# Retention's values and gates: seven half-size products over half of the input features

## The chip, the cores and the metric

The kernel runs on one core of a Trainium2 chip. Its time is the device time of one execution in microseconds (us); lower is better. Engines are named as the profile names them: PE multiplies matrices (PEld is its weight load), DVE and ACT are the vector and the scalar engine, POOL is GpSimd, SP only issues transfers here. PE writes to PSUM, eight "banks" of 128 x 512 fp32; everything else lies in SBUF.

## The reference

Two transformer stacks follow each other on 512 tokens of 1024 features. The change touches one part, retention, in the second block:

```python
def retention(h, w_in, w_out):
    H, dk, dv, C = RET_HEADS, RET_QK_DIM, RET_V_DIM, CHUNK      # 4, 256, 512, 64
    proj = h @ w_in                                             # 512 x 1024 by 1024 x 6144
    q = proj[..., :D_MODEL].reshape(B, S, H, dk)
    k = proj[..., D_MODEL:2 * D_MODEL].reshape(B, S, H, dk)
    v = proj[..., 2 * D_MODEL:4 * D_MODEL].reshape(B, S, H, dv)
    g = proj[..., 4 * D_MODEL:]
...
    y = ((y - mu) * lax.rsqrt(var + EPS)).reshape(B, S, H * dv).astype(h.dtype)
    return (jax.nn.silu(g) * y) @ w_out                         # 512 x 2048 by 2048 x 1024
```

For each head there are so five products with weights: queries, keys, values, gates, and the head's share of the output.

## The kernel before

**Precision.** Every fp32 operand is split in a high and a low part (`w_hi`, `w_lo`, `h_hi`, `h_lo`), and each product is made by three matmuls: high by high, high by low, low by high. For a weight, ACT copies the raw fp32 values to `w_hi` and POOL subtracts, `w_lo = w_raw - w_hi`, in four quarters.

**Units.** Weights come in units of 128 x 2048 values, in a fixed list (`plan`). Unit n lies in slot n % 2 of `w_raw`, `w_hi` and `w_lo`. So ACT may write the high part of unit n only when PE has finished unit n - 2 (`act_split` waits for `blocks_done`), POOL follows ACT, and PE waits for the quarters that it needs (`pe_weights`). SP loads the raw values ahead, when the slot's low part has been made.

**A head of retention** (`step`) is software-pipelined by one head: with the queries, keys, values and gates of head h, PE works on the scores, the values' sum, the transposes and the output of head h - 1. The order on PE is scores, queries, values' sum, keys, transposes, values in two halves of the input features (`v0`, `v1`), gates likewise (`g0`, `g1`), output. Queries, keys, each half of the values and each half of the gates are one unit and 48 matmuls of 512 columns.

**Seven products.** The outputs of heads 0 and 1 are made by a Strassen-Winograd scheme: instead of eight quarter products, seven (P1 to P7) of 12 matmuls, on sums of quarters. DVE makes the sums of the activations (`feature_sums`) and of the weights (`out_weight_sums`: four sums of 128 x 1024 from the two raw units `o0`, `o1`), which form two further units, `c` and `d`, without a load. DVE adds each product to the residual (`add_products`); the last add is "kept" to the last rows. Heads 2 and 3 have plain outputs (`held`, `last_output`). The products of one output stand in four pairs of banks.

Names of the tiles in the profile: `w_raw`, `w_hi`, `w_lo` are the slots; `act_hi`, `act_lo` the turned head output and the sums; `split_hi`, `split_lo` the values in two parts (`rv_hi`, `rv_lo`); `tokbuf` and `work` hold tables and scratch (the weight sums are written to both); `x_residual` is the residual.

## Time and profile before

| | |
|---|---|
| median of 3 runs | 2454.49 us (2453.12 to 2454.64) |
| profiled execution | 2452.95 us; span 2451.2 us, granted PE clock 0.999 |
| busy share | PE 99%, DVE 63%, POOL 51%, ACT 41% |
| one head of retention with a seven-product output | 97.3 us on PE (head 1 in the program: from 1762.79 to 1860.07 us of the span) |

The span is the time from the first to the last instruction in the profile; the profiled execution took 1.75 us more than it. A row of a timeline gives the start, the duration, the engine, the line, the operation with out<-in, and how many such instructions it joins; in brackets the idle time ahead of it and what ended it.

### The profile page before, as it was taken

What the parts mean: (1) busy time and instruction counts of PE and PEld (TensorE: products, weight loads), DVE (VectorE), ACT (ScalarE), POOL (GpSimd) and SP (SyncE); (2) the same over time, 40 slices, a digit from 0 to 9 for tenths busy, and PEclk for the clock granted to TensorE, in tenths of its full rate; (3) what the DMA queues carried; (4) which work ended last, traced back from release to release, by engine and by line L of the source; (5) the groups of instructions that cost most, each with busy time, mean ns of one, the idle gap of its engine ahead of it and who ended that gap; (6) DMA issues with size and microseconds to landing.
All of it is one profiled execution on the core that took longest, in us unless ns stands there. A gap on an engine that the chain in (4) does not pass through costs nothing.

```text
span 2451.2 us, 31979 instructions
## 1 busy us (share of the span) xinstructions
PE 2436.9 (99%) x11921; PEld 2027.5 (83%) x11921; DVE 1537.4 (63%) x2027; ACT 997.6 (41%) x1360; POOL 1261.7 (51%) x895
## 2 busy tenths in 40 slices
PE   9999999999999999999999999999999999999998
PEld 8778888888888888888888888888888888888887
DVE  6657777886585777784334566666246543466667
ACT  4445444444565444444324333333233323433332
POOL 4224555654333555554323666665446543566664
PEclk9999999999999999999999999999999999999999
DMA  6212333332222233333221333333322222333222
GB/s 184 67 52 91 103 103 103 103 118 83 76 69 87 86 103 103 103 103 104 69 69 52 120 103 103 103 104 112 103 69 86 86 86 86 95 103 103 96 98 82
DMA packets 173704, 230.94 MB, mean 94 GB/s; under 512 B 11670, under 2 KB 128540, under 8 KB 173468
## 3 DMA queue, kind: packets, MB, share of 16 engines
q1 hardware_dynamic: 173596, 229.44, 28.4%
q8 instruction: 75, 1.23, 0.2%
q14 instruction: 33, 0.27, 0.0%
HBM read 227.32 MB, written 2.10 MB: 94 GB/s over the span
## 4 chain that ended last, share of the span: by engine, by line
PE 66%; issue 19%; POOL 12%; DVE 2%; ACT 0%; DMA 0%; POOLq 0%; SPq 0%; DVEq 0%; ACTq 0%
POOL w_lo L780 12%; PE banks L884 11%; PE banks L886 11%; PE banks L885 11%; PE banks L1683 6%; PE banks L1681 6%; PE banks L1682 6%; PE banks L895 1%; PE banks L897 1%; PE banks L896 1%; PE banks L1167 1%; PE banks L1188 1%; PE banks L1136 1%; PE banks L1123 1%; PE banks L1142 1%
## 5 line engine op out<-in xcount | busy, mean ns | idle before, releaser
L780 POOL TENSOR_TENSOR w_lo<-w_raw,w_hi 128x512 fp32r<-128x512 f32 (+1 forms) x820 | 1177.2, 1468 | 1170.2 <-ACT w_hi L1979 1153.2
L884 PE MATMUL banks<-h_hi,w_hi 128*128 128x512 f32 x1448 | 567.3, 392 | 0.3 <-POOL w_lo L780 0.3
L1979 ACT ACTIVATE w_hi<-w_raw 128x2048 fp32r<-128x2048 f32 x204 | 390.3, 1913 | 428.5 <-PE banks L886 174.3
L886 PE MATMUL banks<-h_hi,w_lo 128*128 128x512 f32 x1448 | 563.6, 389 | 0.0
L885 PE MATMUL banks<-h_lo,w_hi 128*128 128x512 f32 x1448 | 563.4, 389 | 0.0
L884 PEld LDWEIGHTS banks<-h_hi,w_hi 128*128 128x128 f32 x1448 | 271.8, 188 | 61.8 <-issue 4.2
L885 PEld LDWEIGHTS banks<-h_lo,w_hi 128*128 128x128 f32 x1448 | 271.9, 188 | 57.2 <-issue 1.2
L886 PEld LDWEIGHTS banks<-h_hi,w_lo 128*128 128x128 f32 x1448 | 271.8, 188 | 56.6
L3098 DVE TENSOR_TENSOR work<-banks,work 128x512 f32<-128x512 f32 x44 | 30.4, 690 | 191.7 <-PE banks L886 191.7
L1681 PE MATMUL banks<-w_hi,act_hi 128*128 128x512 f32 x352 | 136.9, 389 | 0.0
L1682 PE MATMUL banks<-w_lo,act_hi 128*128 128x512 f32 x352 | 136.9, 389 | 0.0
L1683 PE MATMUL banks<-w_hi,act_lo 128*128 128x512 f32 x352 | 136.9, 389 | 0.0
L3140 DVE TENSOR_TENSOR work<-work,banks 128x1024 f32<-128x1024 f32 x80 | 97.7, 1221 | 18.7 <-PE banks L1683 9.9
L2283 ACT ACTIVATE act_hi<-work 128x1280 fp32r<-128x1280 f32 x26 | 33.2, 1277 | 184.0 <-DVE work L3007 184.0
L1681 PE MATMUL banks<-split_hi,act_hi 128*128 128x512 f32 x264 | 102.7, 389 | 0.0
L1682 PE MATMUL banks<-split_lo,act_hi 128*128 128x512 f32 x264 | 102.7, 389 | 0.0
L1683 PE MATMUL banks<-split_hi,act_lo 128*128 128x512 f32 x264 | 102.7, 389 | 0.0
L2701 DVE CUSTOM_DVE_ANT_0 work<-banks,consts 128x128 f32<-128x128 f32 (+3 forms) x128 | 57.4, 488 | 70.9 <-PE banks L1178 25.7
L3022 DVE TENSOR_TENSOR split_lo<-tokbuf,split_hi 128x1536 fp32r<-128x1536 f32 x26 | 46.9, 1802 | 85.1 <-ACT split_hi L2291 85.1
L1814 PE MATMUL banks<-w_hi,h_hi 128*128 128x512 f32 x256 | 99.9, 390 | 0.0
L1816 PE MATMUL banks<-w_hi,h_lo 128*128 128x512 f32 x256 | 99.6, 389 | 0.0
L1815 PE MATMUL banks<-w_lo,h_hi 128*128 128x512 f32 x256 | 99.6, 389 | 0.0
(351 smaller groups left out, 4754.1 us busy)
## 6 DMA issues: line engine op xcount, KB each, us to landing
w_raw<-in_ffn_w_in SPq DMA_DIRECT2D x44, 1024.0 KB, 5.1
w_raw<-in_ffn_w_up SPq DMA_DIRECT2D x32, 1024.0 KB, 5.3
w_raw<-in_ffn_w_down SPq DMA_DIRECT2D x52, 512.0 KB, 4.5
w_raw<-in_ret_w_in SPq DMA_DIRECT2D x24, 1024.0 KB, 5.2
w_raw<-in_ffn_w_out SPq DMA_DIRECT2D x36, 512.0 KB, 4.3
w_raw<-in_diff_w_qkv SPq DMA_DIRECT2D x12, 1024.0 KB, 5.1
w_raw<-in_fox_w_in SPq DMA_DIRECT2D x12, 1024.0 KB, 5.2
w_raw<-in_ret_w_out SPq DMA_DIRECT2D x8, 1024.0 KB, 5.0
```

The lines of the kernel that those rows point to most:

```text
L780: nc.gpsimd.tensor_tensor(m.w_lo[:, sl, at], m.w_raw[:, sl, at], m.w_hi[:, sl, at].bitcast(F32), ALU.subtract)\
L884: mm(out, hi, x[0][:, k, :], start=k == 0, stop=False)
L885: mm(out, hi, x[1][:, k, :], start=False, stop=False)
L886: last = mm(out, lo, x[0][:, k, :], start=False, stop=k == kc - 1)
L1681: mm(out, hi, w[0], start=begin, stop=False)
L1682: mm(out, hi, w[1], start=False, stop=False)
L1683: last = mm(out, lo, w[0], start=False, stop=end)
L1814: mm(out, hi, w[0][:, k, :], start=part == 0 and k == 0, stop=False)
L1815: mm(out, hi, w[1][:, k, :], start=False, stop=False)
L1816: last = mm(out, lo, w[0][:, k, :], start=False, stop=part == 1 and k == 3)
L1979: m.nc.scalar.activation(m.w_hi[:, sl, 0:width], m.w_raw[:, sl, 0:width], ACT.Copy).then_inc(m.sem("w_hi_ready"), 1)
L3140: v.tensor_tensor(out, out, bank, ALU.add).then_inc(s(f"{t}_evicted"), 1)
```

## The change

The first half of the input features of values and gates is no longer multiplied plainly. For each head, the second half (`v1`, `g1`; the new `second_rows`) stays plain and is computed first; the first half of both together is one 512 x 512 by 512 x 1024 product, made by the seven products of 12 matmuls (`values_and_gates`, through `seven`). Its weight quarters are those of `v0` and `g0`, with two units of sums, `e` and `f`. The products P2, P3 and P4 are accumulated onto the plain halves that stand in the banks; the others are added by DVE (`make_values_and_gates`).

The output of head h - 1 (heads 0 and 1) moves from the end of the head to between `v1` and `g1`. Because the plain values then hold four banks, the products of the output now alternate between two pairs of banks.

```diff
-OUT_BANKS = {OUT_P1: 2, OUT_P2: 4, OUT_P5: 6, OUT_P3: 0, OUT_P6: 2, OUT_P4: 4, OUT_P7: 6}
+OUT_BANKS = {P1: 2, P2: 4, P3: 2, P5: 4, P6: 2, P4: 4, P7: 2}
+SEVEN = (P1, P2, P3, P5, P6, P4, P7)
+GATE_BANKS = {P1: GATES_LAST, P2: VALUES_FIRST, P3: GATES_FIRST, P5: GATES_LAST, P6: VALUES_FIRST, P4: VALUES_LAST, P7: VALUES_FIRST}
...
+    for h in range(RH):
+        if h:
+            scores(h - 1)
+            features(h, "q", 0), features(h, "q", 1)
+            values(h - 1)
+        features(h, "k", 0), features(h, "k", 1)
+        if h:
+            turn(h - 1)
+        second_rows(h, "v")
+        if ("o", h - 1) in GROUPS:
+            produced_output(h - 1)
+        second_rows(h, "g")
+        values_and_gates(h)
...
+    def second_rows(h, x):
...
+            for k in range(4):
+                if n == 0:
+                    pe_weights(m, pe, [name], None, k + 1)
+                hi, lo = (a[:, 4 + k, t * P:(t + 1) * P] for a in x_h)
+                out = b[bank + t % 2][:, :]
+                mm(out, hi, w[0][:, k, :], start=k == 0, stop=False)
+                mm(out, hi, w[1][:, k, :], start=False, stop=False)
+                last = mm(out, lo, w[0][:, k, :], start=False, stop=k == 3 and bank == GATES_LAST)
...
+    def produced_output(head):
...
+            elif product == P3:
+                wait("kept", GROUPS.index(group) + 1)
+                wait("added", base + out_added(P1))
+                wait("o_sums_lo", 2 * head + 2)
+            elif product != P2:
+                wait("added", base + out_added({P5: P2, P6: P3, P4: P5, P7: P6}[product]))
```

DVE gets new work: once, for head 0, the sums of the input (`input_sums`, ten chained operations of 128 x 512 on `h_hi`, `h_lo`), and for each head the low parts of these sums (`input_sums_low`), the four weight sums of `v0` and `g0`, and the adds that make values and gates:

```diff
+        if ("o", h - 1) in GROUPS:
+            output_sums(h - 1)
+            output_sums_low(h - 1)
+            weight_sums(("o", h - 1))
+            add_products(h - 1)
+        input_sums_low(h)
+        weight_sums(("v", h))
+        make_values_and_gates(h)
```

On SP the loads follow the new order of units, and the load of the next norm's gain (512 KB) moves from head 0 to behind the loads of head 3's weights, since the input sums use its place.

On DVE, around the output of head 0, these rows stood before (L3225 is the low part of the turned head, L3324 that of the values, L3234 to L3247 are the activations' sums and their low parts, L3257 to L3262 the first three weight sums; the names in brackets are the semaphores waited for):

```order
L3225 TENSOR_TENSOR act_lo<-banks,act_hi 128x512 [waits ret_o_hi] x2
L3324 TENSOR_TENSOR split_lo<-banks,split_hi 128x512 [waits ret_v_in] x4
L3234 COPY work<-banks 128x512 [waits ret_turned]
L3236 TENSOR_TENSOR work<-work,banks 128x512 [waits relu_mlp_mixed]
L3237 TENSOR_TENSOR work<-banks,work 128x512
L3239 TENSOR_TENSOR work<-work,banks 128x512 [waits relu_mlp_mixed]
L3241 TENSOR_TENSOR work<-banks,work 128x512 [waits relu_mlp_mixed]
L3245 TENSOR_TENSOR act_lo<-work,act_hi 128x1536 [waits relu_mlp_a_hi]
L3247 TENSOR_TENSOR act_lo<-work,act_hi 128x2x256 [waits relu_mlp_a_hi]
L3257 TENSOR_TENSOR tokbuf<-w_raw 128x1024 [waits ret_k_roped,w_landed1,w_landed0]
L3259 TENSOR_TENSOR w_raw<-w_raw 128x1024 [waits relu_mlp_w_mixed]
L3262 TENSOR_TENSOR work<-tokbuf,w_raw 128x1024 [waits relu_mlp_a_lo]
```

These stand there now (L3339 the low part of the turned head, L3392 to L3405 the activations' sums, L3418 to L3423 the four weight sums; the adds of the products follow):

```order
L3339 TENSOR_TENSOR act_lo<-banks,act_hi 128x512 [waits ret_o_hi] x2
L3392 COPY work<-banks 128x512 [waits ret_turned]
L3394 TENSOR_TENSOR work<-work,banks 128x512 [waits relu_mlp_mixed]
L3395 TENSOR_TENSOR work<-banks,work 128x512
L3397 TENSOR_TENSOR work<-work,banks 128x512 [waits relu_mlp_mixed]
L3399 TENSOR_TENSOR work<-banks,work 128x512 [waits relu_mlp_mixed]
L3403 TENSOR_TENSOR act_lo<-work,act_hi 128x1536 [waits relu_mlp_a_hi]
L3405 TENSOR_TENSOR act_lo<-work,act_hi 128x2x256 [waits relu_mlp_a_hi]
L3418 TENSOR_TENSOR tokbuf<-w_raw 128x1024 [waits ret_k_roped,w_landed0,w_landed1]
L3420 TENSOR_TENSOR w_raw<-w_raw 128x1024 [waits relu_mlp_w_mixed]
L3421 TENSOR_TENSOR work<-tokbuf,w_raw 128x1024
L3423 TENSOR_TENSOR work<-w_raw,work 128x1024 [waits relu_mlp_w_mixed]
```

The sums of activations and weights were separated from the transposes by the values' low parts, which waited for 96 matmuls of PE, and stood ahead of an output behind the gates; now they follow the transposes directly, and the output's first product follows 48 matmuls behind the transposes.

At the end of that output DVE went on so before (L3286 are adds of products, `blocks_done` is PE's, L3214 and L3217 the scores' decay and its low part):

```order
L3286 TENSOR_TENSOR x_residual<-x_residual,banks 128x2x512 [waits blocks_done]
L3286 TENSOR_TENSOR work<-work,banks 128x1024 [waits relu_mlp_evicted,blocks_done]
L3286 TENSOR_TENSOR x_residual<-x_residual,work 128x2048 [waits relu_mlp_evicted]
L3214 TENSOR_TENSOR work<-banks,tokbuf 128x512 [waits ret_scores,relu_mlp_evicted]
L3214 TENSOR_TENSOR work<-banks,tokbuf 128x384 [waits ret_scores]
L3214 TENSOR_TENSOR work<-banks,tokbuf 128x128 [waits ret_scores]
L3214 TENSOR_TENSOR work<-banks,tokbuf 128x256 [waits ret_scores]
L3217 TENSOR_TENSOR act_lo<-work,act_hi 128x512 [waits ret_ra_hi] x2
```

Now the low part of the input sums (L3380, L3384) and the weight sums of `v0` and `g0` (L3418, L3420) stand between:

```order
L3449 TENSOR_TENSOR x_residual<-x_residual,banks 128x2x512 [waits blocks_done]
L3449 TENSOR_TENSOR work<-work,banks 128x1024 [waits relu_mlp_evicted,blocks_done]
L3449 TENSOR_TENSOR x_residual<-x_residual,work 128x2048 [waits relu_mlp_evicted]
L3380 TENSOR_TENSOR act_lo<-gain,act_hi 128x1024 [waits softmax_q_in]
L3384 TENSOR_TENSOR split_lo<-work,split_hi 128x512 [waits softmax_q_in]
L3384 TENSOR_TENSOR split_lo<-rstd_rows,split_hi 128x512 [waits softmax_q_in]
L3418 TENSOR_TENSOR tokbuf<-w_raw 128x1024 [waits w_lo_ready,ret_k_roped,w_landed1,w_landed0]
L3420 TENSOR_TENSOR w_raw<-w_raw 128x1024 [waits relu_mlp_w_mixed]
```

Three low parts and the next weight sums now follow the last add, where the decay of the next scores followed before.

On ACT, the end of the same output and what follows it stood so before (L1979 copies a raw unit to `w_hi`; L2450 and L2452 do so for the units `c` and `d`; then come the next head's `q` and `k`, and L2400, the scores' high part):

```order
L2450 ACTIVATE w_hi<-work 128x2048 [waits blocks_done,relu_mlp_w_mixed]
L2452 ACTIVATE w_hi<-tokbuf 128x1024 [waits blocks_done]
L1979 ACTIVATE w_hi<-w_raw 128x2048 [waits blocks_done,w_landed0]
L1979 ACTIVATE w_hi<-w_raw 128x2048 [waits blocks_done,w_landed1]
L2400 ACTIVATE act_hi<-work 128x512 [waits ret_decayed] x2
```

And now (L2490 and L2492 copy the two halves of the output's second unit, L2499 copies P1 out of its banks, L2504 and L2508 are the units `c` and `d`, the first L2043 is `g1`, the second `v0`):

```order
L2490 ACTIVATE w_hi<-w_raw 128x1024 [waits blocks_done,w_landed0]
L2492 ACTIVATE w_hi<-w_raw 128x1024 [waits relu_mlp_w_mixed]
L2499 ACTIVATE work<-banks 128x1024 [waits blocks_done]
L2504 ACTIVATE w_hi<-work 128x2048 [waits blocks_done,relu_mlp_w_mixed]
L2508 ACTIVATE w_hi<-tokbuf 128x1024 [waits blocks_done]
L2043 ACTIVATE w_hi<-w_raw 128x2048 [waits blocks_done,w_landed1]
L2520 ACTIVATE act_hi<-gain 128x1024 [waits blocks_done]
L2522 ACTIVATE split_hi<-work 128x512
L2522 ACTIVATE split_hi<-rstd_rows 128x512
L2043 ACTIVATE w_hi<-w_raw 128x2048 [waits blocks_done,w_landed0]
```

The unit behind the output's `c` and `d` was the next head's `q`, and on PE the scores stood between `d` and `q`; now it is `g1`, which PE takes directly behind `d`.

## Rows read from the trace of the kernel before

**Rows 1.** The page: the span, and the engines' busy time.

```profile
span 2451.2 us, 31979 instructions
PE 2436.9 (99%) x11921; PEld 2027.5 (83%) x11921; DVE 1537.4 (63%) x2027; ACT 997.6 (41%) x1360; POOL 1261.7 (51%) x895
```

**Rows 2.** Busy time by window, head 2 of retention: length, then each engine.

```profile
1860.00:1957.00 97.00, 97.00 (x435) 79.62 (x434) 53.95 (x64) 33.64 (x34) 55.21 (x41) 1.00 0.27 87
```

**Rows 3.** Timeline of PE in head 1: scores, two values' matmuls, P7, next scores.

```profile
1762.79 4.48 PE L1827 MATMUL banks<-work 128*128 128x512 f32 x16
1798.16 0.39 PE L1814 MATMUL banks<-w_hi,h_hi 128*128 128x512 f32 x1
1825.36 0.39 PE L1814 MATMUL banks<-w_hi,h_hi 128*128 128x512 f32 x1
1857.35 0.39 PE L895 MATMUL banks<-w_hi,act_hi 128*128 128x512 f32 x1
1860.07 4.48 PE L1827 MATMUL banks<-work 128*128 128x512 f32 x16
```

**Rows 4.** Timeline of DVE in head 1: transposes' low part, first and last activation sums.

```profile
1798.45 1.94 DVE L3225 TENSOR_TENSOR act_lo<-banks,act_hi 128x256 fp32r<-128x256 f32 x4
...
1820.68 0.68 DVE L3234 COPY work<-banks 128x512 f32<-128x512 f32 x1
...
1827.26 1.77 DVE L3247 TENSOR_TENSOR act_lo<-work,act_hi 128x512 fp32r<-128x512 f32 x1
```

**Rows 5.** Timeline of DVE in head 1: weight sums, a product's add, the last add.

```profile
1833.58 1.23 DVE L3257 TENSOR_TENSOR tokbuf<-w_raw 128x1024 f32<-128x1024 f32 x1 [4.54 <-issue]
...
1839.30 2.19 DVE L3264 TENSOR_TENSOR work<-w_raw,work 128x1024 f32<-128x1024 f32 x1
...
1845.06 1.21 DVE L3286 TENSOR_TENSOR x_residual<-x_residual,banks 128x1024 f32<-128x1024 f32 x1
...
1861.53 2.74 DVE L3286 TENSOR_TENSOR x_residual<-x_residual,work 128x2048 f32<-128x2048 f32 x1
```

**Rows 6.** Timeline of POOL in head 1: a unit, `c`, `d`, and `q`'s quarters.

```profile
1832.37 8.04 POOL L780 TENSOR_TENSOR w_lo<-w_raw,w_hi 128x512 fp32r<-128x512 f32 x4 [3.89 <-ACT w_hi L1979]
1848.70 5.06 POOL L858 TENSOR_TENSOR w_lo<-work,w_hi 128x512 fp32r<-128x512 f32 x4
1853.72 2.83 POOL L858 TENSOR_TENSOR w_lo<-tokbuf,w_hi 128x256 fp32r<-128x256 f32 x4
...
1859.61 2.51 POOL L780 TENSOR_TENSOR w_lo<-w_raw,w_hi 128x512 fp32r<-128x512 f32 x2 [3.05 <-ACT w_hi L1979]
...
1865.38 2.99 POOL L780 TENSOR_TENSOR w_lo<-w_raw,w_hi 128x512 fp32r<-128x512 f32 x2
```

**Rows 7.** Timeline of ACT in head 1: the high part of the next `q`.

```profile
1857.61 1.92 ACT L1979 ACTIVATE w_hi<-w_raw 128x2048 fp32r<-128x2048 f32 x1 [7.16 <-PE banks L897]
```

**Rows 8.** Head 0: timelines of PE, DVE and POOL.

```profile
1719.27 0.39 PE L1814 MATMUL banks<-w_hi,h_hi 128*128 128x512 f32 x1
1721.40 0.69 DVE L3202 TENSOR_TENSOR work<-rope_cos,tokbuf 128x512 f32<-128x512 f32 x1
1721.52 5.45 POOL L780 TENSOR_TENSOR w_lo<-w_raw,w_hi 128x512 fp32r<-128x512 f32 x4 [5.44 <-ACT w_hi L1979]
```

**Rows 9.** The last head: PE's scores and values' sum, DVE's low parts.

```profile
2035.59 0.59 PE L1827 MATMUL banks<-work 128*128 128x512 f32 x1
2045.39 0.39 PE L1839 MATMUL banks<-split_hi,act_hi 128*128 128x512 f32 x1
2040.44 4.01 DVE L3217 TENSOR_TENSOR act_lo<-work,act_hi 128x512 fp32r<-128x512 f32 x3
```

**Rows 10.** The page: weight loads from issue to landing (KB each, us).

```profile
w_raw<-in_ret_w_in SPq DMA_DIRECT2D x24, 1024.0 KB, 5.2
```

**Rows 11.** Windows at the span's end: PE's busy time, DVE's, and the granted clock (third from the end).

```profile
2444.00:2445.00 1.00, 0.03 (x1) 0.00 (x0) 0.90 (x4) 0.47 (x3) 0.60 (x1) 1.00 0.00 0
...
2448.00:2449.00 1.00, 0.00 (x0) 0.00 (x0) 0.00 (x0) 0.00 (x0) 0.00 (x0) 0.64 0.97 383
```

More of the change, by code:

```diff
@@ L329, in plan, with seven @@
     swiglu("sw0")
+    def seven(group):
+        for n in range(4):
+            unit(group_unit(group, n), int(n < 2))
+        for n, part in SEVEN:
+            done(group_unit(group, n), part)
     for h in range(RH + 1):
@@ new lines, in seven @@
+    def seven(group, x_of, banks, before, onto):
+        for product in SEVEN:
+            n, part = product
+            name = group_unit(group, n)
+            if n == 1:
+                pe_weights(m, pe, [name], None, 2 if product == P3 else QUARTERS)
+            else:
+                pe_weights(m, pe, [name], None, QUARTERS if part or n == 3 else 2)
+            before(product)
+            w = tuple(a[:, slot([name]), 1024 * part:1024 * part + 1024].rearrange("p (k n) -> p k n", k=2) for a in (m.w_hi, m.w_lo))
+            for t in range(2):
+                last = pe_tokens(m, b[banks[product] + t][:, :], w, x_of[product], 2, t, 512, 0, product not in onto)
+            last.then_inc(s("blocks_done"), 1)
@@ new lines, in turn, with held @@
+    def turn(head):
+        wait("gated", TT * head + TT)
+        for c in range(4):
+            for q in range(TT):
+                last = nc.tensor.transpose(b[2 + c][:, q * P:(q + 1) * P], m.ry[:, q, c * P:(c + 1) * P], m.ident)
+            last.then_inc(s("ret_turned"), 1)
+    def held(half, tiles):
+        h = RH - 2
+        name = f"ret.o{half}{h}"
+        if 0 in tiles:
+            pe_weights(m, pe, [name])
+        for n in tiles:
+            if half:
+                wait("acc", n + 1)
+            else:
+                wait("made", made(RH - 1, "kept 7" if n < 2 else "v3"))
+            pe_tokens(m, b[RET_BANKS[n]][:, :], weight(m, [name], 2048, 4), (m.act_hi[:, 0:4, :], m.act_lo[:, 0:4, :]), 4, n, 512)\
+                .then_inc(s("blocks_done"), 1)
@@ L1942, in pe_program @@
+    last = RH - 1
+    wait("o_lo", 4 * last)
+    scores(last)
+    held(0, (0, 1))
+    values(last)
+    held(0, (2, 3)), held(1, (0, 1))
+    turn(last)
+    held(1, (2, 3))
+    last_output()
 def pe_program(m, pe):
@@ L2464, in act_end @@
+    split(f"ret.o1{RH - 2}")
+    last = RH - 1
+    decays_high(last)
+    normalize(last)
+    split(f"ret.o0{last}")
+    turned(last)
+    split(f"ret.o1{last}")
 def act_end(m, act):
@@ new lines, in dve_retention @@
+    for h in range(RH):
+        if h:
+            decays(h - 1)
+        elif h == 0:
+            dve.wait_ge(*m.upto("ret_tables_in", 32))
+        take("q", h)
+        if h:
+            head_norm(h - 1, lambda: None)
+        take("k", h)
+        if h == 0:
+            input_sums()
+        if h:
+            for c in range(4):
+                low(h - 1, c, c, 256 if ("o", h - 1) in GROUPS and c < 2 else T)
+        if ("o", h - 1) in GROUPS:
+            output_sums(h - 1)
[5 more added lines that the diff above has]
+        make_values_and_gates(h)
@@ new lines, in dve_retention, with third_and_fourth, add @@
+    last = RH - 1
+    decays(last)
+    wait("added", NADDS * RET_PRODUCED)
+    held(0), held(1)
+    def third_and_fourth():
+        held(2), held(3)
+    head_norm(last, third_and_fourth)
+    held(4), held(5)
+    for c in range(3):
+        low(last, c, RET_SLOTS[c])
+    held(6)
+    low(last, 3, RET_SLOTS[3])
+    held(7)
+    def add(n):
+        half, tile = RET_TAIL[n]
+        block = TT * half + tile
+        dve_add_block(m, dve, "ret", block, b[RET_LAST_BANKS[n]], [f"ret.o{half}{last}"], tile, None, None, False, False, block + 1)
@@ L3360, in dve_end, with add_upto @@
+    done = [0]
+    def add_upto(tile):
+        for n in range(done[0], RET_COMPLETE[tile]):
+            add(n)
+        done[0] = RET_COMPLETE[tile]
+    end(add_upto)
 def dve_end(m, dve, add):
```

871 lines of the change are left out of this document (443 added, 428 removed).

## The prediction

> **What bounds the kernel now.** I read the page first. PE is busy for 2436.9 of 2451.2 us [rows 1], so the time is PE's stream plus whatever it is made to wait. The windows over retention then show whether anything is left to win besides matmuls: in head 2's window PE is busy for 97.00 of 97.00 us, the granted clock is 1.00, and DVE and POOL are busy for only 54 and 55 [rows 2]. So nothing waits there today, a removed matmul is worth its full spacing, and every new wait of PE costs its full length. The timelines of the single engines give the durations. On PE, two matmuls of the same line that stand 120 matmuls apart start at 1798.16 and 1825.36 [rows 3]: 0.2267 us each (the 0.39 of a row overlaps the next). So 12 matmuls, one small product, take 2.72 us, 24 take 5.44, 48 take 10.88.
>
> **What is removed.** Values and gates of a head took 4 units of 48 = 192 matmuls; now 96 for the plain half and 7 x 12 = 84, so 180. Four heads save 48 matmuls, and 48 x 0.2267 = **10.9 us**. Nothing else leaves PE. The rest of the working is a search for the places where PE now waits.
>
> **The key to the added waits: DVE and POOL take turns.** A DVE sum of 128 x 1024 with both inputs in SBUF took 1.23 us when it came first and 2.19 when POOL was at work; POOL's four quarters took 8.04 us beside four such sums [rows 5, 6] but 5.06 beside adds from PSUM [rows 6], 1.26 a quarter. 2.19 is about 1.1 of its own plus most of a quarter, and 8.04 is 5.06 plus about three sums: one waits until the other's instruction is over, alternately. I use 1.1 for a sum, 0.6 for one of 128 x 512, 1.26 for a quarter.
>
> **(a) The output's third product waits for the first one's add.** Measured from the scores of the head (1762.79), the matmuls behind the transposes begin at 34.7 (one triple before 1798.16) [rows 3]. `v1` takes 10.88, so P1 starts at 45.6 and P3 could start at 51.0. But P1 and P3 now share banks, so P3 waits for P1's add, and DVE does that behind the weight sums. DVE's last low part of the turned head ends at 37.6 (1800.39); activation sums and their low parts took 8.35 from 1820.68 to 1829.03 [rows 4], of which the last operation's 1.77 would be 0.7 without POOL (its size took 0.68): 7.25, so the weight sums start at 44.9. POOL comes to the second output unit at about 46.9 (end of `v1`, and half of a 1.92 us copy on ACT [rows 7]), so two sums run free (1.2 + 1.1) and two behind a quarter (2.2 each): 51.7. The add takes 1.2 [rows 5]: 52.9, a wait of 2.0 us. Bounds: all four free, 49.5 and 50.7, no wait; all as before (7.9 from 1833.58 to 1841.49), 3.1. I take 2.0, for heads 0 and 1: **4.0**. The products behind it wait for an add that has a whole product's time; copying P1 (ACT) lies under the sums.
>
> **(b) The plain gates find their weights unmade.** `g1` follows the short unit `d` (P7 alone). Its slot is free when P4 ends, one product before P7 ends. The unit in this place was `q`, and its rows tell what comes: P7 started at 1857.35 [rows 3], ACT copied from 1857.61 to 1859.53 [rows 7], POOL made two quarters by 1862.12, then the last add (asked for at 1861.53, done at 1864.27) held the third back, and the fourth began only at 1865.38 [rows 5, 6]. Before, the scores (4.4 us of PE) and the slower need of `q` covered this. Now PE wants the first quarter 2.72 after P7's start and one more each 0.68 us; it gets them at 3.5, 4.8, 8.0, and the fourth at 10.4, since the low part of the input sums (1.1), new behind the last add, takes its turn first. The first tile then ends at 11.1 instead of 5.4: 5.7 us. Bounds: bare quarters, 2.26 + 4 x 1.26 + 0.7 = 8.0, a wait of 2.6; without the turn of the input sums 4.6. Twice 5.7: **11.4**, the largest term.
>
> **(c) Head 0's weights are late.** The ten chained input sums start when DVE ends the keys, at 1722.1 [rows 8]. POOL began a unit at 1721.52, so four sums alternate with quarters (4 x 1.86) and six run at 0.7: 1733.7. ACT must copy these sums high (three copies, about 2.1) before it copies `v0` (1.9): POOL starts at 1737.8 and then alternates with the four weight sums; two quarters are there at 1742.1, four at 1746.8. PE, with `v1` at 1719.27 [rows 8] and two units of 10.88, wants them at 1741.0 and, with P1 started at 1742.1, at 1744.8. Wait 1.1 + 1.9: **3.0**. Bounds: 0 without any meeting (POOL would be done at 1738), and 3.5.
>
> **(d) The last head.** Behind head 3's P7 stands the plain output of head 2, which wants all four quarters. POOL starts 2.26 after P7's start as in (b); one sum (the gates' last add) takes a turn: 4 x 1.26 + 1.1 = 8.4, against P7 and scores, 2.72 + 4.4 = 7.1 (scores: 2035.59 to 2045.39 less 24 matmuls [rows 9]). Wait 1.3. Then the values' sum wants the scores' low part. DVE now first finishes values and gates (to about 9.5), then decays (1.7) and makes the low part beside POOL in 4.0 [rows 9]: 15.2, against 8.4 + 5.4 + 0.2 = 14.0: 1.2. Together **2.5**, bounds 0 and 3.5. In heads 1 to 3 the same low part is wanted only after `q`, at 17.9, and is hidden.
>
> **(e) The new product groups.** The chain third unit, fourth unit repeats the output's: before, POOL began `c` 7.7 after P1 (1841.0, six products before 1857.35) and ended `d` at 15.5, with P7 at 16.3 [rows 3, 6]. Two low parts of values (0.6 each) now take turns in `d`'s place: 16.5, a wait of 0.16, four times: **0.6**, bounds 0 and 2.
>
> **At nothing.** SP: output loads move ahead of the gates', landing 5.2 us after issue [rows 10]; `o1` is issued when `v1`'s low part is made (about 22) and wanted at 44.9. `g0` is issued at the end of `g1`'s low part, 10.4 after P7's start, lands 5.2 later, and ACT copies it at the end of `g1`, at 19; the gain's load has a head's time. ACT's larger copies and the two SiLU pairs lie under PE's 10.9 us units. DVE's 16 or so added operations a head find 43 us of its window idle [rows 2], except where named.
>
> **Sum:** -10.9 + 4.0 + 11.4 + 3.0 + 2.5 + 0.6 = **+10.6** on the profiled 2452.95 (span plus 1.75), 2463.6; the median stands 1.5 above that execution, so **2465**.
>
> **Rivals.** *No meeting (faster).* If these sums, strided and in other places, did not hold POOL up, (a), (c) and (e) vanish, (d) is 0.2 and (b) bare quarters, 2 x 2.55: -10.9 + 5.3 = -5.6, **2449**. It decides where all waits stay below 6.0. Against it: 2.19 beside 1.23, and 8.04 beside 5.06. The Trainium skill, "SBUF — State Buffer", section "Who interferes with whom", says that a DVE instruction with two SBUF inputs contends with a GpSimd instruction that reads SBUF, and that the loser blocks fully; the rows agree. *The gates' tile waits only for bare quarters (same).* If the last add slips behind POOL's quarters, (b) is 5.1 in all: +4.3, **2459**. Against it: the third quarter's delay stands in today's rows. *The clock falls too (slower).* In (b) PE does 12 matmuls in 8 us. The granted clock fell to 0.64 in the window four us after the last matmul (2444) [rows 11], half speed being 1.2 of 2.4 GHz, while it is 1.00 through retention [rows 2]. If after each (b) one tile's 12 matmuls ran at the lower level, 2 x 2.7 more: **2470.5**. "TensorE: Matmul & The Clock Gate", section "The HAM clock gate", in the Trainium skill says that an idle array goes back to 1.2 GHz; no row has PE half fed, so the trace neither bears it out nor denies it here.
>
> **How the numbers follow.** A measurement of this kernel tells about 0.2%, 4.9 us, from no change. The forecast gets 0.58, no meeting 0.12, bare quarters 0.15, the clock 0.10; 0.05 are left for waits that I did not find, all slower or the same. Slower: 0.58 + 0.10 + 0.02 = 0.70; same 0.15 + 0.02 = 0.17; faster 0.13. The range, 2452 to 2471, takes the clock rival and the near half of the other bounds; terms (a) to (e) at their lower ends would end at 2449.
>
> **What would show it.** Right: PE busy falls by 10.9 us while its waits grow by some 21; among them PE at the plain rows of the gates waiting for POOL about 11 us in all in two places, and at the output's third product for a DVE add about 4. Wrong: no PE wait at the gates' first tile (then the rest nets near zero), DVE sums at 1.2 us beside POOL, or a granted clock below 1.

## The result, and the profile after

The changed kernel takes 2468.87 us (median of 4 executions, 2468.85 to 2470.88) against 2453.80 for the kernel before beside it: 15.1 us more, a ratio of 1.0064 with a 95% interval of 1.0046 to 1.0081. It is slower. The forecast was 2465, range 2452 to 2471. One execution of a kernel below, first_values_early, took 3335 us at a granted clock of 0.68 and is left out of its median.

The page of the changed kernel, to be read beside [rows 1]:

```profile
span 2467.1 us, 32061 instructions
PE 2437.3 (99%) x11873; PEld 2021.3 (82%) x11873; DVE 1631.3 (66%) x2103; ACT 1027.0 (42%) x1388; POOL 1310.4 (53%) x927
```

PE issues 48 matmuls fewer than in [rows 1], as the change says, and yet is busy 0.4 us longer, where 10.9 us less was forecast. Of these 11.3 us, 4.4 and 4.5 lie in heads 1 and 2. Busy time counts a matmul for as long as it runs: one that runs slower counts for more, and so do those around a wait, whose 0.39 to 0.50 us no longer overlap the next.

What PE waited for, by line (us in total, how often, longest):

```profile
PE banks L1853 <- POOL w_lo L810: 8.8, 8, 2.3
PE banks L934 <- POOL w_lo L885: 3.7, 2, 1.8
PE banks L934 <- POOL w_lo L810: 2.7, 4, 1.4
...
PE banks L1936 <- DVE act_lo L3330: 1.1, 1, 1.1
```

L1853 is the plain half of values and gates (`second_rows`), L934 the seven products and the plain output, L1936 the values' sum. All four rows are places that the prediction named: (b), (a), (c) with the first wait of (d), and the second wait of (d); the third row also has 0.3 us from outside retention. A wait costs PE more than its idle time: around the idle 1.43 us of (c), matmuls start at 1744.20, 1746.02 and 1746.35, not 0.2267 apart, so 1.7 us are lost.

The timeline of PE in head 1 shows (a) and (b): the output's P1, its P3, then the first tile of the plain gates `g1`, a matmul behind it, P1 of values and gates, and the next scores, which answer to the last row of [rows 3].

```profile
1808.32 0.39 PE L934 MATMUL banks<-w_hi,act_hi 128*128 128x512 f32 x1
1815.76 0.47 PE L934 MATMUL banks<-w_hi,act_hi 128*128 128x512 f32 x1 [1.84 <-POOL w_lo L885]
1826.83 0.39 PE L934 MATMUL banks<-w_hi,act_hi 128*128 128x512 f32 x1
1830.51 0.47 PE L1853 MATMUL banks<-w_hi,h_hi 128*128 128x512 f32 x1 [0.80 <-POOL w_lo L810]
1831.66 0.50 PE L1853 MATMUL banks<-w_hi,h_hi 128*128 128x512 f32 x1 [0.23 <-POOL w_lo L810]
1834.93 0.50 PE L1853 MATMUL banks<-w_hi,h_hi 128*128 128x512 f32 x1 [2.31 <-POOL w_lo L810]
1837.14 0.80 PE L1853 MATMUL banks<-w_hi,h_hi 128*128 128x512 f32 x1 [0.90 <-POOL w_lo L810]
1837.73 0.63 PE L1854 MATMUL banks<-w_lo,h_hi 128*128 128x512 f32 x1
1838.15 0.63 PE L1855 MATMUL banks<-w_hi,h_lo 128*128 128x512 f32 x1
1848.49 0.39 PE L934 MATMUL banks<-w_hi,h_hi 128*128 128x512 f32 x1
1867.82 1.45 PE L1924 MATMUL banks<-work 128*128 128x512 f32 x3
```

P3 starts 2.0 us later than two products behind P1. On DVE the four weight sums begin at 1807.42 and take 1.22, 1.23, 2.31 and 2.20 us; then come the first adds (1.21 us for one of this size in [rows 5]), and P3 starts 1.47 us behind the start of the first:

```profile
1814.29 2.53 DVE L3449 TENSOR_TENSOR x_residual<-x_residual,banks 128x1024 f32<-128x1024 f32 x2
```

P7 starts at 1826.83. The four quarters of `g1` reach PE 3.7, 4.8, 8.1 and 10.3 us later; 3.5, 4.8, 8.0 and 10.4 were forecast. But the matmuls behind the fourth quarter stand 0.43 us apart, not 0.2267. From P7 to P1 of values and gates it is 21.66 us, where 12 + 48 matmuls of 0.2267 take 13.60: 8.06 us lost, not 5.7 (8.41 in head 2, from 1931.92 to 1953.93). Windows over this stretch (length, then busy time of PE, PEld, DVE, ACT and POOL; the third number from the end is the granted clock):

```profile
1830.00:1833.00 3.00, 1.89 (x6) 0.97 (x6) 2.97 (x2) 2.79 (x3) 3.00 (x3) 1.00 0.00 0
1833.00:1837.00 4.00, 1.30 (x3) 0.53 (x3) 4.00 (x3) 0.00 (x0) 4.00 (x2) 0.80 0.00 0
1837.00:1840.00 3.00, 2.86 (x7) 2.31 (x8) 2.31 (x2) 0.00 (x0) 3.00 (x3) 0.50 0.57 147
1840.00:1843.00 3.00, 3.00 (x10) 2.38 (x9) 0.64 (x1) 0.00 (x0) 2.93 (x3) 0.64 0.52 202
1843.00:1846.00 3.00, 3.00 (x15) 2.44 (x14) 2.97 (x3) 1.03 (x1) 0.00 (x0) 1.00 0.00 0
```

PE was busy for 3.19 of the 7 us from 1830 to 1837; then the granted clock is 0.50 (the lower level, 1.2 of 2.4 GHz), and it is back at 1.00 after 1843. In [rows 2] it is 1.00 for a whole head.

Stage by stage, from scores to scores, with the 2.72 us of the 12 matmuls that each head saves:

| stretch | before | after | lost, without the saving |
|---|---|---|---|
| head 0 (first matmul of the values to scores) | 43.52 | 43.25 | 2.45 |
| head 1 | 97.28 | 105.08 | 10.52 |
| head 2 | 97.30 | 105.43 | 10.85 |
| head 3 | 78.22 | 75.80 | 0.30 |
| last scores to the end | 415.61 | 418.05 | 2.44 |

The losses add up to 26.6, less 10.9 saved: 15.7 of the 15.9 us between the two spans.

### The profile page after: what moved, and what is told of

It is laid out like the page before. It is cut to its first block, busy times and chain, and to the rows that moved or that the text cites. A ratio compares the mean times of both kernels' runs of the same rounds, so it can differ in the third digit from the quotient of the medians.

```text
span 2467.1 us, 32061 instructions
## 1 busy us (share of the span) xinstructions
PE 2437.3 (99%) x11873; PEld 2021.3 (82%) x11873; DVE 1631.3 (66%) x2103; ACT 1027.0 (42%) x1388; POOL 1310.4 (53%) x927
## 3 DMA queue, kind: packets, MB, share of 16 engines
q8 instruction: 75, 1.23, 0.2%
## 4 chain that ended last, share of the span: by engine, by line
PE 78%; issue 11%; POOL 7%; DVE 3%; ACT 1%; DMA 0%; SPq 0%; POOLq 0%; DVEq 0%; ACTq 0%
PE banks L923 13%; PE banks L924 12%; PE banks L925 12%; POOL w_lo L810 6%; PE banks L1720 6%; PE banks L1722 6%; PE banks L1721 6%; PE banks L934 3%; PE banks L936 3%; PE banks L935 3%; PE banks L1853 1%; PE banks L1854 1%; PE banks L1855 1%; POOL w_lo L885 1%; PE banks L1206 1%
## 5 line engine op out<-in xcount | busy, mean ns | idle before, releaser
L810 POOL TENSOR_TENSOR w_lo<-w_raw,w_hi 128x512 fp32r<-128x512 f32 (+1 forms) x796 | 1156.9, 1485 | 1103.2 <-ACT w_hi L2043 1086.1
L2043 ACT ACTIVATE w_hi<-w_raw 128x2048 fp32r<-128x2048 f32 x198 | 378.9, 1913 | 376.8 <-PE banks L925 164.1
L1720 PE MATMUL banks<-w_hi,act_hi 128*128 128x512 f32 x352 | 136.9, 389 | 0.0
L1721 PE MATMUL banks<-w_lo,act_hi 128*128 128x512 f32 x352 | 136.9, 389 | 0.0
L1722 PE MATMUL banks<-w_hi,act_lo 128*128 128x512 f32 x352 | 136.9, 389 | 0.0
L934 PE MATMUL banks<-w_hi,act_hi 128*128 128x512 f32 x272 | 106.7, 392 | 4.8 <-POOL w_lo L885 3.7
L3257 DVE TENSOR_TENSOR work<-work,banks 128x1024 f32<-128x1024 f32 x80 | 97.7, 1221 | 18.8 <-PE banks L1722 9.9
L936 PE MATMUL banks<-w_hi,act_lo 128*128 128x512 f32 x272 | 105.9, 389 | 0.0
L935 PE MATMUL banks<-w_lo,act_hi 128*128 128x512 f32 x272 | 105.8, 389 | 0.0
```

What stands on the lines that cost most here:

```text
L810: nc.gpsimd.tensor_tensor(m.w_lo[:, sl, at], m.w_raw[:, sl, at], m.w_hi[:, sl, at].bitcast(F32), ALU.subtract)\
L934: mm(out, hi, w[0][:, k, c0:c0 + n], start=begin and k == 0, stop=False)
L935: mm(out, hi, w[1][:, k, c0:c0 + n], start=False, stop=False)
L936: last = mm(out, lo, w[0][:, k, c0:c0 + n], start=False, stop=end and k == kc - 1)
L1720: mm(out, hi, w[0], start=begin, stop=False)
L1721: mm(out, hi, w[1], start=False, stop=False)
```

## The experiments

The theory after the result: (a) and (b) are waits as forecast, and in (b) the clock falls as well, which was only a rival. Rivals: the quarters are late for another reason than turns of DVE and POOL; the slow matmuls come from POOL and DVE working beside them; or the waits only show where time is lost anyway. Every kernel below is the changed one with the edit shown, timed beside the kernel before; `...` stands for lines that are not shown. The table gives the medians' distance to that kernel (the changed kernel: 15.1 us), and the ratio with its interval. What an edit "won" is 15.1 us less its distance. Starts and windows are those of one profiled execution of each kernel.

| kernel | median, us | above before, us | ratio (95%) |
|---|---|---|---|
| gates_by_chunk | 2462.11 | 9.0 | 1.0037 (1.0024 to 1.0051) |
| fillers | 2465.29 | 12.1 | 1.0048 (1.0034 to 1.0061) |
| last_add_late | 2462.70 | 9.5 | 1.0040 (1.0026 to 1.0054) |
| two_sums_first | 2465.21 | 12.1 | 1.0048 (1.0034 to 1.0062) |
| p7_from_psum | 2464.30 | 9.8 | 1.0037 (1.0024 to 1.0050) |
| chunks_and_psum | 2458.00 | 3.5 | 1.0016 (1.0007 to 1.0024) |
| first_values_early | 2468.60 | 14.1 | 1.0059 (1.0046 to 1.0072) |
| two_sums_fillers | 2460.45 | 6.5 | 1.0027 (1.0017 to 1.0038) |
| two_sums_values | 2463.03 | 9.1 | 1.0037 (1.0024 to 1.0051) |
| all_four | 2451.34 | -3.1 | 0.9990 (0.9981 to 0.9999) |

**gates_by_chunk: the plain gates chunk by chunk**

```diff
+        if x == "g" and ("o", h - 1) in GROUPS:
+            for k in range(4):
+                pe_weights(m, pe, [name], None, k + 1)
+                for t in tiles:
...
+                    hi, lo = (a[:, 4 + k, t * P:(t + 1) * P] for a in x_h)
+                    out = b[bank + t % 2][:, :]
+                    mm(out, hi, w[0][:, k, :], start=k == 0, stop=False)
...
+            return
```

> In heads 1 and 2 the plain gates' 48 matmuls run chunk by chunk over all four tiles, not tile by tile, so that each quarter of the weights on POOL feeds 12 matmuls (2.7 us) where it fed 3 (0.7 us). Theory (most of the loss is PE waiting at the gates' first tile for quarters of weights, and running the matmuls behind it at half the clock): quarters come at the same 3.7, 4.8, 8.1, 10.3 us behind the start of P7, PE waits only for the first (about 0.8), the third is there nearly when wanted, and the stretch from P7 to P1 of the values and gates falls from 21.7 to about 14.4 us; the granted clock stays at 1.00. Twice 7.3: about -14.5 us, 2454.4. If only the waits but not the lower clock came from there: about -9.5, 2459.4. Rival (the time went into the changed product groups and the sums on DVE, and the wait is only where it shows): the wait moves to the values' P1, and the time stays within 2 us of the changed kernel's 2468.9.

Measured: 9.0 above the kernel before, so 6.1 won, not 14.5. The first half of the theory holds: the first wait is 0.70, the next three are gone, the clock is 1.00 in all windows from 1824 to 1860, and P7 to P1 takes 14.61 us (1826.87 to 1841.48). But from P1 of values and gates to the scores it is now 23.10 us, 19.33 before this edit: 3.8 of the 7.1 are lost again. PE's waits in head 1, and then two rows of SP's queue and of DVE:

```profile
1830.45 0.50 PE L1845 MATMUL banks<-w_hi,h_hi 128*128 128x512 f32 x1 [0.70 <-POOL w_lo L810]
1847.60 0.50 PE L934 MATMUL banks<-w_hi,split_hi 128*128 128x512 f32 x1 [0.40 <-POOL w_lo L885]
1852.04 0.50 PE L934 MATMUL banks<-w_hi,act_hi 128*128 128x512 f32 x1 [1.43 <-POOL w_lo L885]
...
1837.20 0.37 SPq L576 DMA_DIRECT2D w_raw<-in_ret_w_in  x1
...
1842.53 1.63 DVE L3433 TENSOR_TENSOR tokbuf<-w_raw 128x1024 f32<-128x1024 f32 x1 [3.11 <-issue]
```

The load of `g0` goes out at 1837.20, when POOL has read the last quarter of `g1` from the same slot, and needs 5.2 us [rows 10]. DVE's first weight sum begins at 1842.53, when it has landed, and meets POOL; the products behind wait for its sums. The changed kernel has this too (issued at 1837.11, first sum at 1842.37), but there P1 came only at 1848.49, and nothing showed.

**fillers: idle matmuls where PE waited**

```diff
+                if n == 0 and x == "g" and ("o", h - 1) in GROUPS:
+                    for _ in range((3, 1, 10, 6)[k]):
+                        mm(b[GATES_LAST + 1][:, :], x_h[0][:, 4, 0:P], x_h[0][:, 0, :], start=True, stop=True)
                 if n == 0:
                     pe_weights(m, pe, [name], None, k + 1)
```

> PE gets 3, 1, 10 and 6 idle matmuls ahead of the four quarters of the gates' first tile in heads 1 and 2; they write a PSUM bank that is overwritten afterwards, and the result is unchanged. They take about 0.7, 0.2, 2.3 and 1.4 us, as long as PE waited there, so the quarters should come no later. Theory (about 2.4 us of each place are matmuls at the lower of the two clock levels after PE was half fed): the granted clock stays at 1.00 through both places, the matmuls behind are 0.227 us apart, and the time falls by about 4.8 us, to 2464. Rival (the matmuls behind the waits are slow because POOL and DVE are at work beside them): their spacing stays at 0.427 with the fillers too, and the time stays at 2468.9 or grows by what the fillers overrun.

Measured: 12.1 above before, 2.9 won of the 4.8 expected. In head 2 it is as the theory has it: the idle matmuls (L1851) fill the time in which PE waited, the first real matmul on the fourth quarter starts 28.86 us after the output's P1 (28.80 in the changed kernel), and those behind it are 0.23 apart:

```profile
1912.47 0.39 PE L934 MATMUL banks<-w_hi,act_hi 128*128 128x512 f32 x1
...
1936.59 2.44 PE L1851 MATMUL banks<-h_hi 128*128 128x512 f32 x10
1939.88 1.54 PE L1851 MATMUL banks<-h_hi 128*128 128x512 f32 x6
1941.33 0.50 PE L1856 MATMUL banks<-w_hi,h_hi 128*128 128x512 f32 x1
1942.13 0.39 PE L1856 MATMUL banks<-w_hi,h_hi 128*128 128x512 f32 x1
1942.36 0.40 PE L1857 MATMUL banks<-w_lo,h_hi 128*128 128x512 f32 x1
...
1969.67 0.59 PE L1927 MATMUL banks<-work 128*128 128x512 f32 x1
```

From the output's P1 to the scores head 2 takes 57.20 us; in the changed kernel it was 59.82 (1913.43 to 1973.25). DVE and POOL do the same work beside it, so the rival of slow matmuls beside them falls: **2.6 us of this place is the clock alone**. In head 1 the gates win 2.3 in the same way: from P7 to P1 it is now 19.37 us in both heads, 21.66 and 22.01 before the edit. But up to the scores head 1 won only 0.6 us, and the windows there say why: behind the wait at P3, 1.84 us as in the changed kernel, the clock is below 1.00, which it was not in the changed kernel.

```profile
1815.00:1818.00 3.00, 2.57 (x9) 2.15 (x10) 1.40 (x2) 0.99 (x1) 3.00 (x4) 0.81 0.94 294
1818.00:1821.00 3.00, 3.00 (x9) 2.30 (x9) 1.22 (x1) 0.00 (x0) 3.00 (x3) 0.62 1.03 393
```

Two of the five executions, at mean granted clocks of 1.000 and 0.999, took 2463.8 and 2463.9 us, the 2464 that was expected; the profiled one, at 0.998, took 2465.29.

**last_add_late: DVE's last add behind POOL's four quarters**

```diff
             if into == "last rows":
+                dve.wait_ge(*m.upto("w_lo_ready", QUARTERS * (INDEX[f"ret.g1{head + 1}"] + 1)))
```

> In heads 1 and 2 the last add of the output (two SBUF inputs, 128x2048 with the kept part) waits on DVE until POOL has made the four quarters of the plain gates' weights. Theory (POOL and DVE take turns, so the add holds the third quarter and the input sums' low part the fourth): the quarters come at about 3.6, 4.9, 6.1 and 7.4 us behind P7 and not at 3.7, 4.8, 8.1, 10.3; PE waits 2.6 instead of 4.2 to 5.6 at the first tile. The gain is 5 to 6 us in all by the waits, and up to 11 if the granted clock does not fall either: 2458 to 2464. Rival (POOL's quarters are slow for another reason, such as the arrival of weights or the copy on ACT): the third and fourth quarter still come at 8.1 and 10.3, and the time stays or grows by what the late add holds up.

Measured: 9.5 above before, 5.6 won, at the near end of what was expected. PE's first tile of `g1`:

```profile
1830.68 0.47 PE L1853 MATMUL banks<-w_hi,h_hi 128*128 128x512 f32 x1 [0.80 <-POOL w_lo L810]
1831.85 0.50 PE L1853 MATMUL banks<-w_hi,h_hi 128*128 128x512 f32 x1 [0.23 <-POOL w_lo L810]
1833.09 0.50 PE L1853 MATMUL banks<-w_hi,h_hi 128*128 128x512 f32 x1 [0.28 <-POOL w_lo L810]
1834.33 0.50 PE L1853 MATMUL banks<-w_hi,h_hi 128*128 128x512 f32 x1 [0.28 <-POOL w_lo L810]
```

The quarters come 1.24 us apart, which is the 1.26 of [rows 6], and the clock stays at 1.00. So it was DVE's addition, not the copy or the load, that held the third quarter. From P7 to P1 it is 16.29 us, 5.4 less than in the changed kernel, and 2.7 are still lost there to the bare quarters. Behind P1 1.5 are lost again (20.87 us to the scores, not 19.33): DVE now began the input sums' low part at 1837.59 and the weight sums at 1843.21.

**p7_from_psum: the same add with one input from PSUM**

```diff
-            (P6, "kept"), ("kept", (0, 1)), (P4, (1, 0)), (P7, "kept"), ("kept", "last rows"))
+            (P6, "kept"), ("kept", (0, 1)), ("kept", "last rows"), (P4, (1, 0)), (P7, "last rows"))
...
             if into == "last rows":
-                x, more = m.x[:, 2:4, :].rearrange("p t (a n) -> p t a n", a=2), kept.unsqueeze(2).broadcast_to([P, 2, 2, 512])
+                x, more = m.x[:, 2:4, :].rearrange("p t (a n) -> p t a n", a=2), more.unsqueeze(2).broadcast_to([P, 2, 2, 512])
```

> In heads 1 and 2 the output's last add takes P7 straight from PSUM onto both blocks of the last rows, behind P7, and the kept sum (SBUF) is added onto them before P7, while POOL has nothing to do; as many adds as before, the same sum in another order. DVE's work behind P7 then reads one input from PSUM. Theory (POOL is held up by DVE's additions with both inputs in SBUF, not by DVE's work as such): the gates' quarters come at 3.6, 4.9, 6.1 and 7.4 to 8.5 us behind P7 although DVE adds beside them; PE waits 2.6 to 3.6 at the first tile, and the next weights land about 2 us earlier. The clock stays up, as when the add came late: 7 to 10 us less than the changed kernel, 2459 to 2462. Rival (any addition on DVE holds POOL up): third and fourth quarter stay at 8.1 and 10.3, and the time stays within 2 us of 2468.9.

Measured: 9.8 above before, 5.2 won; 7 to 10 was expected. The mechanism shows: DVE adds from PSUM (L3449, from 1830.55 to 1834.16) while POOL makes the first three quarters, and these come 1.2 us apart; only the fourth meets the input sums (two SBUF inputs) and takes 2.2:

```profile
1831.92 0.47 PE L1853 MATMUL banks<-w_hi,h_hi 128*128 128x512 f32 x1 [0.80 <-POOL w_lo L810]
1833.09 0.50 PE L1853 MATMUL banks<-w_hi,h_hi 128*128 128x512 f32 x1 [0.23 <-POOL w_lo L810]
1834.34 0.50 PE L1853 MATMUL banks<-w_hi,h_hi 128*128 128x512 f32 x1 [0.29 <-POOL w_lo L810]
1836.54 0.50 PE L1853 MATMUL banks<-w_hi,h_hi 128*128 128x512 f32 x1 [1.24 <-POOL w_lo L810]
```

The rival, that any addition on DVE holds POOL up, falls. The Trainium skill, "SBUF — State Buffer", section "Who interferes with whom", says that a DVE instruction with at most one SBUF input does not contend with GpSimd, outside DVE's two-port modes; these rows agree, with quarters 1.17 and 1.25 us apart beside the adds from PSUM. The missing part is the clock: head 1 keeps 1.00, but in head 2 it falls behind P3 (0.58 from 1918 to 1921) and again at the gates (0.70 from 1940 to 1944). Head 2 takes 3.2 us longer than head 1 from the output's P1 to the scores (58.30 and 55.09). The one execution of five whose mean granted clock was 1.000 took 2460.15, within the 2459 to 2462 expected; the others, at 0.997 and 0.998, took 2462.9 to 2464.7.

**two_sums_first: half of the weight sums in DVE's idle time**

```diff
...
+            weight_sums(("o", h - 1), 0)
             output_sums_low(h - 1)
-            weight_sums(("o", h - 1))
+            weight_sums(("o", h - 1), 1)
```

With 0 `weight_sums` makes the first two sums, with 1 the last two.

> In heads 1 and 2, where an output precedes, DVE makes the first two of the four weight sums before the low part of the activation sums (in the 1.55 us in which it waits for ACT), and the last two after it. Theory (the output's third product waits 2.0 us for the first product's add, which stands behind the weight sums on DVE): the add ends about 2.5 us earlier, PE's wait at the third product falls from 2.0 to 0 to 0.5 us, in two places: -3 to -4 us, about 2465.4. Rival (the third product waits for POOL's quarters of the second unit, as the profile names it): the wait stays at about 2 us, or falls only by as much as POOL gets done earlier, and the time stays at 2468.9 within 1.

Measured: 12.1 above before, 3.0 won, and PE's wait at P3 is gone:

```profile
1808.18 0.39 PE L934 MATMUL banks<-w_hi,act_hi 128*128 128x512 f32 x1
1813.71 0.47 PE L934 MATMUL banks<-w_hi,act_hi 128*128 128x512 f32 x1
...
1812.23 1.22 DVE L3454 TENSOR_TENSOR x_residual<-x_residual,banks 128x1024 f32<-128x1024 f32 x1 [1.60 <-ACT work L2499]
```

P3 follows P1 after 5.53 us, 7.44 in the changed kernel: 1.9 a place. POOL began the unit at the same point (1.40 us after P1's start, 1.39 before the edit), and DVE's first add came at 1812.23 and not at 1814.29. P3 starts 1.48 us behind the start of that add, 1.47 in the changed kernel. So the add released P3, as (a) had it, although the row of the changed kernel names POOL. In chunks_and_psum below, the row of this wait in head 2 names DVE's add itself (1.81 us). At the gates the clock still falls, for less long in the profiled execution: from P7 to P1 it is 20.87 us.

**chunks_and_psum: both edits at the gates** (chunks in two pairs, so that the tiles that need P7's add come second; the 6.3 and 3.1 us of the expectation are 7.1 and 3.8 by the rows above)

> Both: the plain gates of heads 1 and 2 chunk by chunk (two chunks of two tiles at a time, so that P7's add is not waited for), and P7 added from PSUM. With the chunks alone the wait went from the gates' first tile (6.3 us won in each place) to the products behind (3.1 lost again), where DVE's weight sums wait for the load of the fourth quarter's slot, issued when POOL ends the plain gates' low parts. Theory (two waits lay over one another, POOL's quarters and the next load, and both hang on the turns of DVE and POOL): the load is issued 2 to 3 us earlier, PE waits about 0.8 at the first tile and under 1 behind it: 12 to 14 us less than the changed kernel, 2455 to 2457. Rival (the sums are held up by DVE's own row of work, not by the load): 3 us a place stay lost, 2462.

Measured: 3.5 above before, 11.6 won; 12 to 14 was expected. The load of `g0` goes out at 1834.97, and DVE's sums begin 2.2 us earlier, measured from the output's P1, than with the chunks alone:

```profile
1834.97 0.37 SPq L576 DMA_DIRECT2D w_raw<-in_ret_w_in  x1
...
1840.10 1.82 DVE L3434 TENSOR_TENSOR tokbuf<-w_raw 128x1024 f32<-128x1024 f32 x1 [2.91 <-issue]
```

What PE waits for behind the gates falls in head 1 from 0.40, 1.43, 0.42 and 0.24 to 0.45 and 0.24. The wait for the load did lie beneath the one for the quarters, and both hang on when POOL ends `g1`.

**first_values_early, and with the early sums two_sums_values**

```diff
+        group = ("v", h)
+        if h == 0:
+            split(f"ret.v0{h}")
         input_sums_high(h)
-        group = ("v", h)
-        split(f"ret.v0{h}")
+        if h:
+            split(f"ret.v0{h}")
```

> In head 0 ACT copies the first unit of values before the three copies of the input sums, not behind them. Theory (PE waits 1.6 us in all in head 0 for quarters that POOL starts late because ACT is held by the chained input sums on DVE): POOL starts about 4 us earlier, both waits of head 0 (0.17 and 1.43) go, and 1.5 to 2.4 us are won: 2466.5 to 2467.4. Rival (the quarters are late because POOL meets the sums, whenever it starts): POOL and the chain then meet for all ten sums, the chain ends later, and the time stays at 2468.9 or grows.

Measured: 14.1 above before; by the intervals no gain. Yet head 0 did get shorter: from `v1` to the scores 41.82 us, 43.25 before the edit:

```profile
1719.74 0.39 PE L1853 MATMUL banks<-w_hi,h_hi 128*128 128x512 f32 x1
1761.56 1.02 PE L1924 MATMUL banks<-work 128*128 128x512 f32 x2
1868.09 1.45 PE L1924 MATMUL banks<-work 128*128 128x512 f32 x3
```

Head 1 then takes 106.53 us (1761.56 to 1868.09) and not 105.08. Behind the wait at P3, again 1.84 us, the clock is 0.50 in this window:

```profile
1815.00:1818.00 3.00, 3.00 (x9) 2.31 (x8) 0.64 (x1) 0.13 (x1) 3.00 (x4) 0.50 1.00 378
```

From P3 to the gates' first matmul it is 16.36 us, 14.75 before the edit: what head 0 won, 1.43, the clock took back. To see whether that reading holds, the wait at P3 was taken away as well:

> The early weight sums and the first values copied early. The first values alone won 1.43 us in head 0 (43.25 to 41.82 us from the last product's start to the scores), but head 1 took 1.45 us longer, since the clock fell behind the third product's wait. Theory (the gain is real and was eaten by that fall): with the wait gone the clock stays up there, and the two gains add up: 3.7 + 1.4 off 2468.9, 2463.8, 1.4 below the early sums alone (2465.2). Rival (what head 0 gains is lost further on whatever the wait, for instance because the loads come no earlier): 2465.2.

Measured: 9.1 above before, 2.9 less than two_sums_first. In the profile head 0 takes 41.81 us, and the windows from 1810 to 1820 are at 1.00. But the profiled execution spans 2461.2 us, as two_sums_first does (2461.3): at the gates the clock was low for longer (0.50 from 1834 to 1838; 21.78 us from P7 to P1, not 20.87). That the gain in head 0 is real and that a fall of the clock took it is shown; its size in the total is not settled to better than 1 to 2 us while the gates still wait.

**two_sums_fillers: no wait at P3, no idle stretch at the gates**

> The early weight sums (no wait left at the output's third product) and the idle matmuls at the gates' first tile, which leave the result as it is. With the idle matmuls alone the clock stayed at 1.00 at both gates, and the stretch from the output's P1 to the scores fell by 2.6 us in head 2, but in head 1 the granted clock now fell behind the third product's wait of 1.84 us (0.61 in one window of 4 us), where it had stayed up before. Theory (any wait of PE in these stretches can cost matmuls at the lower clock level besides its own length): with neither wait left unfed no window of the head is below 1.00, and both heads take 55.2 us from P1 to scores (57.20 less the 2.0 of the third product's wait) against 56.84 with the early sums alone: -3.3, 2461.9. Rival (the fall in head 1 came from the idle matmuls or from elsewhere): a window below 1.00 stays in head 1 and at most half of it is won, 2463.5 or more.

Measured: 6.5 above before, 5.5 less than two_sums_first; 3.3 was expected. No window of 4 us in retention is below 0.97, and the output's P1 to scores takes 55.34 us in head 1 (1810.13 to 1865.47) and 55.35 in head 2, against the 55.2 expected and 56.84 with the early sums alone. The trace bears out 3.0 of it; the profiled execution of two_sums_first, with a mean granted clock of 0.998, took 2463.07, and its median one, at 0.996, 2465.21. The rival, a fall of the clock that comes from the idle matmuls, falls.

**all_four: chunks, P7 from PSUM, early sums, early values**

> All four edits together: the gates chunk by chunk, P7 added from PSUM, the first two output weight sums early, the first values copied early. If the terms are independent, 12 to 14 us, 3.7 us and 1.5 to 2.4 us come off 2468.9: 2449 to 2452, so that the kernel is 1 to 4 us below the one before the change and most of the 10.9 us of removed matmuls is seen. If the terms share a bound (the next load sets the pace of the head whatever comes earlier), the early sums bring nothing more than the chunks: 2454 to 2457.

Measured: 3.1 us below the kernel before, ratio 0.9990 (0.9981 to 0.9999). The rival, a bound that the terms share (2454 to 2457), falls: the edits win 18.2 us together, more than the 11.6, 3.0 and 1.0 that chunks_and_psum, two_sums_first and first_values_early won one by one; in the profiles of the last two the clock still fell. By the two profiles, from the values of head 0 to the end, the kernel is 2.1 us below the one before: 729.87 against 731.93. So 2 to 3 of the 10.9 us of removed matmuls are seen, not most of them; the rest goes to the waits that are left.

The largest of PE's waits; all but 0.3 us of the third row are in retention, and they are all that the edits left there:

```profile
PE banks L1846 <- DVE x_residual L3473: 1.9, 2, 1.0
PE banks L934 <- POOL w_lo L885: 1.4, 4, 0.4
PE banks L934 <- POOL w_lo L810: 1.1, 2, 0.8
PE banks L1952 <- DVE act_lo L3349: 1.1, 1, 1.1
```

L1846 is the plain half here, and waits for P4's add, which now stands behind the kept sum; L1952 is the values' sum of the last head. In retention these waits are 5.2 us of idle time. No window of 4 us in retention has a clock below 0.97. The last head still loses its 2.3 us (from the last scores to the end 417.95, 415.61 before the change). That end was not tried: the decayed scores are written over the kept sum of values and gates, so they can't be made earlier without other memory.

## Why the prediction was right or wrong

The verdict, slower, and the time within the range came out. The sum was 10.6, and the traces have 15.7. Term by term:

| term | forecast, us | measured, us | from |
|---|---|---|---|
| saved matmuls | -10.9 | -10.9 | 48 fewer |
| (a) P3 waits for P1's add | 4.0 | 4.0 | 7.44 less two products of 2.72, two heads |
| (b) weights of `g1` unmade | 11.4 | 11.5 + 4.9 | 8.06 and 8.41, of which 2.3 and 2.6 are the clock (fillers) |
| (c) and (e), head 0 | 3.2 | 2.45 | stages |
| (d) last head | 2.5 | 2.4 | stages |
| rest of (e) | 0.5 | 1.2 | heads 1 to 3 of the stages (21.7), less (a) and (b) |

**Right, with mechanism and size.** (a): the add behind the weight sums, two of them free and two behind a quarter, shown by two_sums_first. (b) without the clock: 5.8 in both heads (19.37 in fillers less 13.60), 5.7 forecast; the quarters came at the forecast times within 0.2 us, and the turns of DVE and POOL behind them are shown by last_add_late and p7_from_psum. (d): idle times of 0.77 and 1.08 at its two places, which cost 1.0 and 1.4 from start to start; 1.3 and 1.2 were forecast. (c) is right in its mechanism, but smaller: idle times of 0.17 and 1.43, which cost 0.4 and 1.7, in place of 1.1 and 1.9. That ACT was held by the chained sums is shown, since copying the values first shortened head 0.

**Wrong: the clock was put among the rivals.** The step that failed is that the sum has nothing for the clock in (b): the forecast, with a chance of 0.58, has it stay up, and "the clock falls too" got 0.10. The rival is what happened, at 2.3 and 2.6 us a place against the 2.7 that it was priced at, and its time, 2470.5, is nearer to 2468.9 than 2465 is. These 4.9 us are nearly all of the 5.1 that the sum lacks; what (c) has too much, (e) has too little. By the prediction's own signs, too, this part was wrong: it named a granted clock below 1, and PE's busy time did not fall by 10.9. The time lies in the range because the range was drawn to take in this rival. The reason for the low chance was that no row had PE half fed. That was a reason for not knowing, not for a clock that stays up: the working itself had PE do 12 matmuls in 8 us, and [rows 11] showed a clock that had fallen in the window that begins four us behind the last matmul. The Trainium skill, "TensorE: Matmul & The Clock Gate", section "The HAM clock gate", gives the lower level for an idle array; here PE was busy for 3.19 of 7 us, and the clock fell.

**Missed, without effect on the time.** Under "At nothing" the load of `g0` was followed to its landing (15.6 us after P7's start; 1842.37 less 1826.83 is 15.5) and then compared with ACT's copy at 19. But DVE's weight sums want it too, and behind two of them stand a copy on ACT and two quarters on POOL before the product that could start at 19.0 (13.60 and two products). It cost nothing only because (b) had made PE late by more. gates_by_chunk brought it out: 3.8 us a place.

## What to carry to other kernels

Where a wait is found that feeds the matrix engine only now and then, price the matmuls behind it at the lower clock level as well, and count that as likely: here 5.8 us of waiting a place cost 2.3 and 2.6 more, while 2.7 us of it, in last_add_late, cost nothing more (the clock stayed at 1.00). When one wait is removed, ask what it has been covering, above all the load that a buffer's last reader releases: an edit that was worth 7.1 us at its own place brought half of that until the reader itself was made faster. And if DVE and POOL share a stretch, let DVE's additions there take an input from PSUM, or put them where POOL has nothing to do.
